# Gates of four tokens interleaved in a PSUM bank, scattered and multiplied in runs of four words

**Trace summary.** The page is one execution under the profiler, slowest core; times in us unless marked ns, Lnnn a source line. Parts: engine busy times, 40 slices in busy tenths (PEclk is TensorE's granted clock), DMA queues, the critical chain, the costliest instruction groups (busy, mean ns, idle before and its releaser), DMA issues.

```text
span 1260.7 us, 25921 instructions
## 1 busy us (share of the span) xinstructions
PE 1221.8 (97%) x8349; PEld 1111.7 (88%) x8349; DVE 1028.6 (82%) x2017; ACT 751.5 (60%) x1372; POOL 483.4 (38%) x315
## 2 busy tenths in 40 slices
PE   7999999999999989999999999999999999999996
PEld 7999999899999979999999888888888888787784
DVE  6999988897987767898998667666756989898886
ACT  6534455555765655546998666666644555555554
POOL 1089923123351028788887000000043443333430
PEclk9999999999999999999999999999999999999999
DMA  9978876553676336555443566565643999999992
GB/s 355 356 246 258 259 263 215 181 163 105 218 266 203 116 101 221 166 182 168 128 130 129 184 186 195 185 191 192 188 180 103 346 373 360 347 371 336 352 351 82
DMA packets 78882, 281.97 MB, mean 224 GB/s; under 512 B 9168, under 2 KB 9552, under 8 KB 78160
## 3 DMA queue, kind: packets, MB, share of 16 engines
q1 hardware_dynamic: 59920, 213.04, 50.8%
q10 hardware_dynamic: 9664, 34.30, 8.1%
q0 software_dynamic: 9216, 33.56, 6.9%
HBM read 278.21 MB, written 2.62 MB: 223 GB/s over the span
## 4 chain that ended last, share of the span: by engine, by line
PE 52%; DMA 10%; DVE 6%; ACT 4%; issue 3%; POOL 2%; DVEq 0%; SPq 0%; ACTq 0%; POOLq 0%
PE ps L2056 16%; PE ps L2620 12%; DMA raw<-stream 10%; PE ps L2622 6%; PE ps L2640 6%; DVE WL L1087 3%; PE ps L2664 2%; ACT WH L544 2%; PE ps L2600 2%; PE ps L2339 1%; DVE ps L1786 1%; PE ps L2227 1%; POOL tmp L1962 1%; PE ps L2206 1%; PE ps L2246 1%
## 5 line engine op out<-in xcount | busy, mean ns | idle before, releaser
L1087 DVE TENSOR_TENSOR WL<-raw,WH 128x1024 fp32r<-128x1024 f32 x319 | 405.5, 1276 | 92.2 <-ACT WH L544 89.5
L544 ACT ACTIVATE WH<-raw 128x1024 fp32r<-128x1024 f32 x392 | 410.3, 1053 | 81.8 <-DMA raw<-stream 61.4
L2056 PE MATMUL ps<-X,WH 128*128 128x256 f32 x1760 | 325.6, 286 | 2.0 <-DVE WL L1087 1.8
L2056 PEld LDWEIGHTS ps<-X,WH 128*128 128x128 f32 x1760 | 273.6, 192 | 3.2 <-DVE WL L1087 2.4
L2640 PE MATMUL ps<-WH,wv 128*128 128x512 f32 x762 | 267.5, 398 | 3.1 <-DVE wv L1740 2.3
L2056 PE MATMUL ps<-X,WL 128*128 128x256 f32 x880 | 248.9, 283 | 0.0
L2026 POOL DMA_INDIRECT fetched<-stream,own_row x64 | 102.5, 1601 | 378.8 <-PE ps L2622 220.7
L2620 PE MATMUL ps<-X,WH 128*128 128x512 f32 x640 | 222.0, 391 | 0.0
L1989 POOL TENSOR_TENSOR WL<-raw,WH 128x1024 fp32r<-128x1024 f32 x73 | 175.5, 2407 | 83.2 <-ACT WH L544 83.0
L2640 PE MATMUL ps<-WL,wv 128*128 128x512 f32 x508 | 199.7, 393 | 0.0
L2640 PEld LDWEIGHTS ps<-WH,wv 128*128 128x128 f32 x762 | 147.3, 193 | 41.8 <-DVE WL L1087 11.7
(11 more groups left out here) (374 smaller groups left out, 2215.1 us busy)
## 6 DMA issues: line engine op xcount, KB each, us to landing
raw<-stream SPq DMA_DIRECT2D x392, 512.0 KB
ada<-adaT ACTq DMA_DIRECT2D x47, 512.0 KB, 4.3
bias<-att_bias ACTq DMA_DIRECT2D x8, 512.0 KB, 5.3
raw<-stream SPq DMA_DIRECT2D x4, 256.0 KB, 5.1
x<-xT ACTq DMA_DIRECT2D x2, 512.0 KB, 6.0
ws<-wsT SPq DMA_DIRECT2D x1, 1024.0 KB, 8.4
lng<-rows SPq DMA_DIRECT2D x1, 1024.0 KB, 9.8
lnb<-rows SPq DMA_DIRECT2D x1, 1024.0 KB, 8.3
```

The source lines that it names most:

```text
L544: act.activation(WH[:, slot, :], raw[:, slot, :], ACT.Copy).then_inc(h_done, 1)
L1087: dve.tensor_tensor(WL[:, slot, :], raw[:, slot, :], WH[:, slot, :].bitcast(F32), ALU.subtract).then_inc(l_done, 1)
L2056: mm = pe.matmul(out_ap, a(kc), b(kc), start=(first and kc == 0 and i == 0), stop=(last and kc == KC - 1 and i == 2))
```

**Starting point.**

| | before |
|---|---|
| median of three runs | 1266.12 us (1265.02 to 1269.52) |
| profiled execution, its own time | 1262.43 us |
| span of the profile | 1260.7 us |
| PE busy | 1221.8 us (97%) |
| DVE busy | 1028.6 us (82%) |
| ACT busy | 751.5 us (60%) |
| POOL busy | 483.4 us (38%) |
| granted TensorE clock, mean | 0.997 |
| one-hot products (line 2600), first to last start | 588.5 to 684.7 us |

**Computes.**

```python
q = (hf @ wq).reshape(T, PEER_HEADS, 2, PEER_DKEY // 2)
sc = jnp.einsum('thpd,pnd->thpn', q, subkeys, preferred_element_type=jnp.float32)
top_v, top_i = lax.top_k(sc, PEER_TOPK)
...
ids = jnp.take_along_axis(cand_id, best_j, axis=-1)
gates = jax.nn.softmax(best_v, axis=-1)
...
ub = jnp.take(u_tab, ib, axis=0)
a = jnp.einsum('td,ted->te', xb, ub, preferred_element_type=jnp.float32)
w = gb * jax.nn.gelu(a, approximate=False)
vb = jnp.take(v_tab, ib, axis=0)
return jnp.einsum('te,ted->td', w.astype(vb.dtype), vb)
```

**Modification.** A bank holds the gates of four tokens. Before, each token's 128 gates (one for each chunk) were contiguous, and the tokens followed each other. After, the four tokens of a chunk lie side by side, so that the output of a product has a step of four words. The scatter's innermost run, read in PSUM and written in `A`, becomes four words where it was one word in `A`. The DVE multiply does the same and is split into two instructions, one for each bank.

```diff
 def gates_out(e):
     act.wait_ge(gate_mm, 2 * e + 2)
-    src = ps[:, gate_bank(e):gate_bank(e) + 2, :].rearrange("p b (t n) -> p (b t) n", t=4)
-    act.activation(A[:, in_place(e):NK, 8 * e:8 * e + 8].rearrange("p j t -> p t j"),
-                   src[:, :, in_place(e):NK], ACT.Copy, scale=1.0 / GATE_SCALE).then_inc(gate_out, 1)
+    src = ps[:, gate_bank(e):gate_bank(e) + 2, :].rearrange("p b (n t) -> p b n t", t=4)
+    act.activation(A[:, in_place(e):NK, 8 * e:8 * e + 8].rearrange("p j (b t) -> p b j t", b=2),
+                   src[:, :, in_place(e):NK, :], ACT.Copy, scale=1.0 / GATE_SCALE).then_inc(gate_out, 1)
...
 def gated_round(e):
     dve.wait_ge(gate_out, e + 1)
     dve.wait_ge(gelu_ready, in_place(e))
-    gates = ps[:, gate_bank(e):gate_bank(e) + 2, :].rearrange("p b (t n) -> p (b t) n", t=4)
-    done = A[:, 0:in_place(e), 8 * e:8 * e + 8].rearrange("p j t -> p t j")
-    dve.scalar_tensor_tensor(out=done, in0=gates[:, :, 0:in_place(e)], scalar=1.0 / GATE_SCALE, in1=done,
-                             op0=ALU.mult, op1=ALU.mult).then_inc(gm_ready, 1)
+    for half in range(2):
+        gates = ps[:, gate_bank(e) + half, :].rearrange("p (n t) -> p n t", t=4)
+        done = A[:, 0:in_place(e), 8 * e + 4 * half:8 * e + 4 * half + 4]
+        gated = dve.scalar_tensor_tensor(out=done, in0=gates[:, 0:in_place(e), :], scalar=1.0 / GATE_SCALE,
+                                         in1=done, op0=ALU.mult, op1=ALU.mult)
+    gated.then_inc(gm_ready, 1)
...
 for part in (1, 0):
-    mm = pe.matmul(ps[:, gate_bank(e) + half, k * P:(k + 1) * P],
+    mm = pe.matmul(ps[:, gate_bank(e) + half, :].rearrange("p (n t) -> p n t", t=4)[:, :, k],
                    O1[:, n, :].bitcast(F16).rearrange("p (i x) -> p i x", x=2)[:, :, part],
                    (O2a, O2b[:, e % 2])[half][:, k, :], start=(part == 1), stop=(part == 0))
```

More of the change, by code:

```diff
@@ L2599, in _ @@
                     for part in (1, 0):
-                        mm = pe.matmul(ps[:, gate_bank(e) + half, k * P:(k + 1) * P], O1[:, n, :].bitcast(F16).rearrange("p (i x) -> p i x", x=2)[:, :, part],
+                        mm = pe.matmul(ps[:, gate_bank(e) + half, :].rearrange("p (n t) -> p n t", t=4)[:, :, k], O1[:, n, :].bitcast(F16).rearrange("p (i x) -> p i x", x=2)[:, :, part],
                                        (O2a, O2b[:, e % 2])[half][:, k, :], start=(part == 1), stop=(part == 0))
```

**Estimate beforehand.** ACT, DVE and PE were taken as nearly full, with PE's own work of about 3.85 us a round as the floor. 1266.1 us less 4 us of PE waits gave 1262 us, range 1258 to 1283.

**Outcome.** The edit cost 1.2% of the run time.

The kernel became slower: median 1281.53 us (1279.52 to 1285.72, 4 runs) against 1267.39 us (1265.02 to 1269.52, 4 runs), a ratio of 1.0121 with a 95% interval of [1.0093, 1.0149]. The profiled execution took 1279.52 us, with a span of 1277.8 us.

What follows compares the result with a forecast made beforehand.

Steps and rivals of the forecast that it cites:

- the term for the products' stepped output: One-hot products in the 24 rounds: cost of writing with a step of four words, price left open, nothing in the sum.
- the sum of 1262 us: Whole kernel: 1266.1 us less a gain of 4 us, with nothing added for the products' stepped output.
- the gain of 4 us: The 24 rounds: shorter ACT scatter and DVE multiply remove PE's waits, 4.3 us in 17 waits, arriving at the end.
- PE's idle time before the products: The 24 rounds: PE's waits for DVE's multiply, 0.18 us in the round shown, 4.3 us over the stage.
- the slower way: The 24 rounds: stepped output slows 16 products, PE needs 4.65 us a round, end 1281 us; slower by over 0.5%: 0.43.
- The factor of two: The 16 products of a round: the step slows them as it slowed ACT, by about two, 0.9 us becoming 1.8.

**Why the prediction was wrong.**

**The main cause.** A one-hot product whose output words lie alone in PSUM, with a step of four, costs PE 0.105 us instead of about 0.055. PE makes 16 of them in each of 24 rounds, between two chunks of the up projection, and had next to nothing to spare there, so a round grew from 4.03 to 4.64 us and the 24 rounds from 99.3 to 112.6 us. With this step alone, and ACT and DVE working in their old order, the rounds took 112.8 us and the kernel 1279.84 us (ratio 1.0080 [1.0051, 1.0108]); with the output contiguous again and all else of the change kept, 93.7 us and 1263.36 us (ratio 0.9966 [0.9938, 0.9995]).

**The step that failed** was the term for the products' stepped output: the sum of 1262 us put it at nothing, because no row had a price for it, and kept only the gain of 4 us. The runs put it at 0.80 us a round: sixteen products took 1.68 us in the changed kernel and 0.88 in the one that writes pairs. Over the stage that is 18.9 us (112.6 against 93.7 us for the 24 rounds), more than three times the 5.6 us that the runs of four words save there. The forecast therefore stood on the wrong side of the kernel before. The prediction had this way written down, with 0.43 for a slower kernel, against 0.47 for no change by more than 0.5%. Its rows gave the reason to lean to it: PE's idle time before the products, all that could be given back, was put at about 4 us, while a doubling of the products would cost 15.

**How near the slower way came, and by what luck.** It gave 4.65 us a round and an end at 1281 us; measured were 4.64 and 1281.53. Its terms do not add up to that: PE's 3.85 us of work and 0.9 us more make 4.75 us, which by the same reckoning ends at about 1283 us. The step added 0.80 us, not 0.9. The sum was 0.10 us short and the term 0.10 too large, and the two cancelled. The factor of two was taken over from ACT's scatter, which was slow for its writes into `A`; that PE's writes into PSUM have nearly the same factor (1.9) was a guess that came true.

**The gain was sized nearly right.** The scatter was to fall from 1525 ns to about 0.9 us and fell to 0.78; the multiply was to fall to about 0.5 us and took 0.49. PE's own work without the step was put at 3.85 us a round; the kernel that wrote in pairs showed 3.84. A gain of 4 us was forecast. With runs of four words and a contiguous output the rounds took 5.6 us fewer than before, and the medians differ by 4.7 us (1268.06 and 1263.36), of which the interval leaves anything from under 1 to about 8. In the changed kernel the gain could not show: ACT then waited 28.7 us for PE's tiles and DVE 23.1 us for its products.

**What in the step costs.** Three variants tell. With a step of two words the product lasts the same 314 ns as with four. With nothing added up in PSUM it is 314 ns as well. With words written in pairs, and gaps of six words between the pairs, it is the 219 ns of a contiguous output. The Trainium skill says, in "PSUM — Partial Sum Buffer", section "Specifications (TRN2)", that any non-contiguous access pattern slows matmuls significantly. The changed kernel's 314 ns agree with it, and the pairs do not: their output isn't contiguous and is at full rate, and the measurement decides. In "Advanced Engine Details and Errata", section "PSUM Cachelines", the Trainium skill has the same sentence and, beside it, for lines of two fp32 values, "Every two consecutive elements should be contiguous for best throughput". That second sentence fits all of the variants.

**The saving on ACT** lay in the writes into `A`. With single words written the scatter took 1513 ns where it read PSUM contiguously and 1541 where it read in steps of four; with runs of four written, 766 where it read them side by side and 768 where it read them 128 words apart; with runs of two, 848. The order of reading in PSUM made next to no difference. The Trainium skill says, in "Advanced Engine Details and Errata", section "SBUF Cachelines", that at least two hits on a line of 16 bytes are needed for full performance. The fall to 848 ns with two words, and the little that four words add, agree with it.

**What stays open.** The 40 tiles of the up projection behind the rounds took 221.5 us in the profiled executions of the kernel before and of the one with the step alone, and 225.8 us in the six others. Neither the stepped output nor the runs of words go with it: the step alone had the shorter time, the old order of words with a contiguous output had either. It is 7 ns a matmul of 512 columns (391 or 398) with PE never idle. It makes the difference of the two spans 17.1 us where the medians differ by 14.1, and no run here shows what sets it.

The clock was not part of it. The windows of the rounds (stretch, its length, busy time of PE, weight loads, DVE, ACT and POOL, granted clock, DMA share, GB/s), in the kernel before, in the kernel after and in the one that writes pairs:

```profile
...
588.00:686.00 98.00, 94.50 (x953) 90.13 (x952) 89.56 (x160) 95.06 (x143) 82.70 (x50) 1.00 0.44 133
...
```

```profile
...
588.00:686.00 98.00, 96.82 (x836) 95.67 (x833) 76.59 (x167) 70.88 (x127) 74.22 (x44) 1.00 0.37 119
...
```

```profile
...
587.00:680.00 93.00, 91.38 (x954) 90.22 (x952) 85.34 (x186) 79.40 (x143) 82.82 (x49) 1.00 0.46 142
...
```

The granted clock is 1.00 in all three. In the kernel before, PE and ACT were about equally full (94.50 and 95.06 of 98 us): shorter work on ACT and DVE could give back only PE's little idle time, while longer work on PE lengthens the round at once. The other two keep PE 98 to 99% busy, and it gets through 836 matmuls in 98 us in the one and 954 in 93 us in the other.

**What to carry to other kernels.**

Before a layout is changed to please the readers of a PSUM bank, look at who writes it. If that is PE and PE has no time to spare, let it write at least two output words side by side, and let ACT or DVE do the reordering while reading. Here that cost them next to nothing: the scatter took 768 ns reading words 128 apart, against 766 reading them side by side. When a change gives the busiest engine an operation that no row prices, weigh its plausible cost against the idle time that the rest could give back at most; here 15 us stood against 4.

**What the runs showed of the hardware.**

- Matmuls of 128 columns that wrote single words into PSUM ran at about half the rate of those that wrote pairs: 0.105 us each against 0.055, at a granted clock of 1.00 (the 2.4 GHz level) in both. That is 252 and 132 cycles, close to two and to one for each column.
- This held for steps of two and of four words alike, with and without adding up; pairs of words with a step of eight ran at the full rate.
- ACT's write of single words, 256 words apart, cost 1.5 us for some 750 words, against 0.85 in runs of two and 0.77 in runs of four. Whether it read PSUM contiguously or in steps changed this by 2% at most.
- A stream of PE matmuls without any wait ran the same 40 tiles in 221.5 or in 225.8 us.
